# Seven small rearrangements at the start, the end and the seams of a three-layer fp32 kernel

### What does this kernel compute?

```python
# layer 0: x comes from DRAM, is normed and projected to q, k, v
qkv = rmsnorm(x, attn_norm) @ attn_w_in                    # 1024 -> 3 x 1024
...
# every layer: h @ w1 -> square(relu) -> @ w2              # 1024 -> 4096 -> 1024
h = h + square(relu(rmsnorm(h, mlp_norm) @ w1)) @ w2
...
# latent attention of the third layer: 8 heads, q and k of 128 + 64 (rotated) values,
# the rotated key part comes from one shared key
s = einsum('bqhd,bkhd->bhqk', q, k) * scale                # D = 192
s = where(key_pos <= q_pos, s, -1e30)
...
# end: p is (256, 256), x is (256, 1024)
out = x + sigmoid(rms_norm(x, norm_ple) @ w_ple_gate) * (p @ w_ple)
```

### What was edited?

- x is loaded in three parts (columns 0 to 255, 256 to 511, 512 to 1023) instead of two. The first weight unit is split and multiplied in two halves. Two turns of x move behind that unit, the dummy matmuls go from 6 + 4 + 4 to 8 + 2 + 2, and the first group splits its units 2 ahead instead of 5.
- The last group, pg1, goes by token tile: tile 0 with 512 columns, tile 1 with 256, and tile 1 with the other 256 (in a bank of score), each over all eight chunks. Its activation, product, addition and store follow per part.
- p is loaded earlier, and turned and split in group bm0 instead of in the last MLP, which loses a wait for that split.
- In the MLP loop, the first unit of the up product waits for each of its two PSUM pairs by itself; the cleared banks of score are cleared after unit 0 of the first up product.
- The rotated keys get a tile with 128 rows for each head, zeros in the rows of the other head (one memset on GpSimd), so that the rotated score product has 128 rows instead of 64. Each of the two key turns is copied by two instructions of 64 rows instead of one of 128.

```diff
-        group(f"pg{n}", w["w_ple_gate_2"], n * HALF, HALF, "x7", DC, 2, 0)
+        group(f"pg{n}", w["w_ple_gate_2"], n * HALF, HALF, "x7", DC, 2 + n, 0)
...
     split("moT", pairs)
+    split("pT", [2])
     split("mixT", pairs)
     split("x6", pairs)
-    split("pT", [2])
...
-            lk_t = sb("lk_t", [MLA_H // 2, S], scope=ph)
+            lk_t = sb("lk_t", [MLA_H, S], scope=ph)
...
+        TAIL = [(0, slice(0, HALF), group_ps("pg1")[:, 0, :]), (1, slice(0, S), group_ps("pg1")[:, 1, 0:S]),
+                (1, slice(S, HALF), score[:, 0, 0:S])]
...
-                cols = slice(n * HALF, (n + 1) * HALF)
+                cols = (slice(0, S), slice(S, HALF), slice(HALF, D))[n]
...
-                    if k == 0:
-                        load_x(1)
+                    if k < 2:
+                        load_x(k + 1)
...
# TensorE, dense group
+                    if k == 0:
+                        pe.wait_ge(lo_half, 1)
+                        for tt in range(TT):
+                            rows = slice(tt * P, (tt + 1) * P)
+                            product(ps[:, tt, :], hi[:, 0, rows], lo[:, 0, rows], w_hi[:, 0, 0:HALF],
+                                    w_lo[:, 0, 0:HALF], True, False)
+                        pe.wait_ge(lo_ready, 1)
+                        for tt in range(TT):
+                            rows = slice(tt * P, (tt + 1) * P)
+                            last = product(ps[:, tt, :], hi[:, 1, rows], lo[:, 1, rows], w_hi[:, 0, HALF:],
+                                           w_lo[:, 0, HALF:], False, False)
+                        last.then_inc(unit_used, 1)
+                        return
...
# TensorE, MLP
                         if u == 0:
+                            pe.wait_ge(up_summed, at(h - 1, it, 2))
+                            up_unit(k, 0, [0])
                             pe.wait_ge(up_summed, at(h, it, 2))
-                        up_unit(k, u, range(2)).then_inc(unit_used, 1)
+                            up_unit(k, 0, [1]).then_inc(unit_used, 1)
+                        else:
+                            up_unit(k, u, range(2)).then_inc(unit_used, 1)
...
+                        if u == 0:
+                            clear(1)
                         if u in slots:
                             slots[u]()
-                    if last_split:
-                        pe.wait_ge(turn_dve, turn[last_split]["dve_end"])
...
                 up_first(k0)
-                for n in range(2):
-                    for tt in range(TT):
-                        pe.matmul(down[n][:, tt, :], zeros[:, 0:P], zeros[:, :], start=True, stop=False)
+                clear(0)
...
-            warm(6)
+            warm(8)
...
             x_turn(0, 0)
-            warm(4)
+            warm(2)
             x_turn(0, 2)
-            warm(4)
-            x_turn(0, 4)
+            warm(2)
...
-            dense("q0", {0: lambda: x_turn(0, 6), 1: bias_slot})
+            dense("q0", {0: lambda: (x_turn(0, 4), x_turn(0, 6)), 2: bias_slot})
...
# TensorE, scores of the latent attention
-                rows = slice(ROPE * (h % 2), ROPE * (h % 2 + 1))
+                if h == 0:
+                    pe.wait_ge(lk_zeroed, 1)
                 for cols, q, k in ((WIDE, slice(P, S), slice(0, S)), (TALL, slice(0, P), slice(0, P))):
                     o = score[:, h % 2, cols]
                     pe.matmul(o, lq_n[:, h, q], lk_n[:, h, k], start=True, stop=False)
-                    last = pe.matmul(o, lq_t[rows, h // 2, q], lk_t[rows, h // 2, k], start=False, stop=True)
+                    last = pe.matmul(o, lq_t[:, h // 2, q], lk_t[:, h, k], start=False, stop=True)
...
-            dense("bm0")
+            dense("bm0", {1: p_turn})
...
-            dense("pg1")
+            g = groups["pg1"]
+            open_pair("pg1")
+            wait_source("x7", DC - 1)
+            for tt, cols, out in TAIL:
+                rows = slice(tt * P, (tt + 1) * P)
+                for k, c0, n in g["units"]:
+                    pe.wait_ge(lo_ready, k + 1)
+                    for j in range(n):
+                        c = c0 + j
+                        at = slice(j * HALF + cols.start, j * HALF + cols.stop)
+                        last = product(out, a_hi[:, c, rows], a_lo[:, c, rows], w_hi[:, k % RING, at],
+                                       w_lo[:, k % RING, at], c == 0, c == DC - 1)
+                last.then_inc(tail_done, 1)
...
# VectorE, rotated keys
+                    wait_turn(dve, name)
+                    dve.wait_ge(lk_zeroed, 1)
+                    dve.tensor_copy(lk_t[0:ROPE, 4 * b:4 * b + 4:2, :], bank[0:ROPE, :, :])
+                    dve.tensor_copy(lk_t[ROPE:P, 4 * b + 1:4 * b + 4:2, :], bank[ROPE:P, :, :]).then_inc(turn_dve, 1)
...
# GpSimd, after the load of the bias
+            pool.memset(lk_t[:, :, :], 0.0).then_inc(lk_zeroed, 1)
...
-            pool.wait_ge(x_ready, x_version(6))
+            pool.wait_ge(turn_filled, turn["roT.14"]["index"] + 1)
```

More of the change, by code:

```diff
@@ L465, in build @@
         turn_dve = sem("turn_dve")
-        x_loaded = [sem(f"x_loaded{i}") for i in range(2)]
+        x_loaded = [sem(f"x_loaded{i}") for i in range(3)]
+        hi_half = sem("hi_half")
+        lo_half = sem("lo_half")
         fgain_t_loaded = sem("fgain_t_loaded")
@@ L545, in build @@
         l_exped = sem("l_exped")
+        lk_zeroed = sem("lk_zeroed")
         l_reced = sem("l_reced")
@@ L551, in build @@
         out_ready = sem("out_ready")
+        tail_done = sem("tail_done")
         out_stored = sem("out_stored")
@@ L693, in _ @@
                     load_down(w2, k + 60, FF // HALF - 1)
-            for n in range(2):
-                for tt in range(TT):
[L696 to L699, removed]
+            parts = [(tt, 0, HALF) for tt in range(TT)] + [(tt, HALF + c.start, HALF + c.stop) for tt, c, _ in TAIL]
+            for i, (tt, c0, c1) in enumerate(parts):
+                sp.wait_ge(out_ready, i + 1)
+                sp.dma_start(out[0, tt * P:(tt + 1) * P, c0:c1], gate[:, tt, c0:c1]).then_inc(out_stored, 16)
+            sp.wait_ge(out_stored, 16 * len(parts))
         @block.tensor
@@ L747, in x_turn @@
                 if v == 0:
-                    pe.wait_ge(x_loaded[c // 4], 16)
+                    pe.wait_ge(x_loaded[min(c // 2, 2)], 16)
                 elif v == 5:
@@ L785, in dense, with mlp @@
                 run_group(name, unit, slots, part)
-            def mlp(m, source, slots, last_slot, last_split=None):
+            def mlp(m, source, slots, last_slot):
                 k0 = mlps[m]
@@ L817, in up, with clear @@
                         if u == 0:
+                            pe.wait_ge(up_summed, at(h - 1, it, 2))
+                            up_unit(k, 0, [0])
                             pe.wait_ge(up_summed, at(h, it, 2))
-                        up_unit(k, u, range(2)).then_inc(unit_used, 1)
+                            up_unit(k, 0, [1]).then_inc(unit_used, 1)
+                        else:
+                            up_unit(k, u, range(2)).then_inc(unit_used, 1)
+                def clear(n):
+                    for tt in range(TT):
+                        pe.matmul(down[n][:, tt, :], zeros[:, 0:P], zeros[:, :], start=True, stop=False)
                 def up_first(k):
@@ L1193, in _, with p_turn @@
             dense("br1")
-            dense("bm0")
+            def p_turn():
+                pe.wait_ge(p_loaded, 16 * TT)
+                transposed("pT.0", chunks_of(p_sb, 0, 2))
+            dense("bm0", {1: p_turn})
             def mix_turn(c):
@@ L1203, in _ @@
             dense("wo1", {2: lambda: (x_turn(6, 0), x_turn(6, 2))}, slice(1, 4))
[L1205 to L1209, removed]
+            mlp(2, "x6", {0: lambda: (x_turn(6, 4), x_turn(6, 6))},
+                lambda: (x_turn(7, 0), x_turn(7, 2)))
             for n in range(2):
@@ L1338, in _ @@
             split_turn("x0.0")
-            split_until(0)
+            act.wait_ge(landed[0], 16)
+            act.activation(w_hi[:, 0, 0:HALF], raw[:, 0, 0:HALF], ACT.Copy).then_inc(hi_half, 1)
+            act.activation(w_hi[:, 0, HALF:], raw[:, 0, HALF:], ACT.Copy).then_inc(hi_ready, 1)
+            split_to[0] = 1
             split_turn("x0.2")
@@ L1386, in copy_heads @@
                         .then_inc(turn_act, 1)
-            split_turn("x0.4")
-            dense("q0", {0: lambda: split_turn("x0.6"), 1: lambda: x_squares(0)}, ahead=AHEAD_0)
+            dense("q0", {0: lambda: (split_turn("x0.4"), split_turn("x0.6")), 1: lambda: x_squares(0)}, ahead=2)
             act.wait_ge(rstd_ready, 1)
@@ L1644, in _ @@
             dense("br1")
-            dense("bm0")
+            dense("bm0", {1: lambda: split_turn("pT.0")})
             dense("bm1", {2: lambda: split_turn("mixT.0"), 3: lambda: split_turn("mixT.2")})
@@ L1653, in _ @@
             x_squares(6)
-            mlp(2, lambda: split_turn("pT.0"))
+            mlp(2)
             split_until(groups["pl0"]["units"][0][0] + 3)
```

(36 more changed lines are left out.)

### What did one profiled run look like?

The page is one execution under the profiler, slowest core; times in us unless marked ns, Lnnn a source line. Parts: engine busy times, 40 slices in busy tenths (PEclk is TensorE's granted clock), DMA queues, the critical chain, the costliest instruction groups (busy, mean ns, idle before and its releaser), DMA issues.

```text
span 1186.1 us, 15870 instructions
## 1 busy us (share of the span) xinstructions
PE 1166.3 (98%) x5716; PEld 960.1 (81%) x5716; DVE 747.9 (63%) x1004; ACT 624.5 (53%) x967; POOL 63.4 (5%) x76
## 2 busy tenths in 40 slices
PE   9999999999999999999999999999999989999997
PEld 6787788888878878888888887777888878888886
DVE  6877656556584756546578788444745666566564
ACT  6686544444558555435465555547653454354343
POOL 3001000000000100000040051000000000000000
PEclk9999999999999999999999999999999999999999
DMA  8543455556555555555466655433555546555552
GB/s 288 191 139 120 164 185 195 184 187 193 151 155 159 160 178 194 185 187 194 156 198 202 183 157 151 126 105 113 173 180 185 187 133 201 189 195 184 189 169 79
DMA packets 94754, 203.44 MB, mean 172 GB/s; under 512 B 7853, under 2 KB 10309, under 8 KB 94704
## 3 DMA queue, kind: packets, MB, share of 16 engines
q1 hardware_dynamic: 93216, 199.61, 52.8%
q0 software_dynamic: 1184, 3.04, 0.8%
q10 hardware_dynamic: 304, 0.14, 0.0%
HBM read 201.70 MB, written 1.06 MB: 171 GB/s over the span
## 4 chain that ended last, share of the span: by engine, by line
PE 93%; DVE 3%; ACT 1%; DMA 1%; POOL 1%; issue 0%; ACTq 0%
PE pair L711 17%; PE pair L713 17%; PE pair L712 17%; PE turn_ps L808 8%; PE pair L808 7%; PE turn_ps L810 4%; PE score L713 4%; PE score L712 4%; PE score L711 4%; PE pair L810 4%; PE turn_ps L739 3%; DVE w_lo L1686 1%; PE score L1121 1%; DVE a_both L1704 1%; PE score L1120 1%; DMA raw<-in_mlstm_w_in 0%
## 5 line engine op out<-in xcount | busy, mean ns | idle before, releaser
L1686 DVE TENSOR_TENSOR w_lo<-raw,w_hi 128x1024 fp32r<-128x1024 f32 (+2 forms) x381 | 457.5, 1225 | 185.7 <-ACT w_hi L1243 184.5
L1243 ACT ACTIVATE w_hi<-raw 128x1024 fp32r<-128x1024 f32 (+2 forms) x381 | 390.9, 1048 | 219.9 <-DMA raw<-in_mlp_w 63.1
L711 PE MATMUL pair<-w_hi,a_both 128*128 128x512 f32 (+2 forms) x544 | 219.3, 403 | 2.3 <-ACT lat_sb L1288 1.4
L713 PE MATMUL pair<-w_hi,a_both 128*128 128x512 f32 (+2 forms) x544 | 210.7, 387 | 0.0
L712 PE MATMUL pair<-w_lo,a_both 128*128 128x512 f32 (+2 forms) x544 | 210.0, 386 | 0.0
L808 PE MATMUL pair<-a_both,w_hi 128*128 128x512 f32 x384 | 143.6, 399 | 1.6 <-DVE up_sum L1732 1.6
L808 PE MATMUL turn_ps<-a_both,w_hi 128*128 128x512 f32 x384 | 142.9, 397 | 1.8 <-DVE p_lo L1702 1.8
L711 PEld LDWEIGHTS pair<-w_hi,a_both 128*128 128x128 f32 x544 | 102.2, 188 | 23.4 <-ACT lat_sb L1288 1.7
L713 PEld LDWEIGHTS pair<-w_hi,a_both 128*128 128x128 f32 x544 | 102.1, 188 | 21.2
L712 PEld LDWEIGHTS pair<-w_lo,a_both 128*128 128x128 f32 x544 | 102.4, 188 | 19.3 <-issue 1.2
L810 PE MATMUL turn_ps<-a_both,w_lo 128*128 128x256 f32 x384 | 107.6, 280 | 0.0
(11 more groups left out here) (377 smaller groups left out, 1646.2 us busy)
## 6 DMA issues: line engine op xcount, KB each, us to landing
raw<-in_mlp_w SPq DMA_DIRECT2D x128, 512.0 KB, 3.3
raw<-in_w_in SPq DMA_DIRECT2D x64, 512.0 KB, 3.6
raw<-in_w_up SPq DMA_DIRECT2D x32, 512.0 KB, 3.5
raw<-in_w_down SPq DMA_DIRECT2D x32, 512.0 KB, 3.2
raw<-in_attn_w_in SPq DMA_DIRECT2D x24, 512.0 KB, 4.6
raw<-in_mlstm_w_in SPq DMA_DIRECT2D x24, 512.0 KB, 3.8
raw<-in_w_br SPq DMA_DIRECT2D x16, 512.0 KB, 3.8
raw<-in_attn_w_out SPq DMA_DIRECT2D x8, 512.0 KB, 3.7
```

Source lines behind the costliest of these rows:

```text
L711: pe.matmul(o, hi, whi, start=start, stop=False)
L713: return pe.matmul(o, lo, whi, start=False, stop=stop)
L1243: act.activation(w_hi[:, k % RING, 0:n], raw[:, k % RING, 0:n], ACT.Copy).then_inc(hi_ready, 1)
L1686: dve.tensor_tensor(w_lo[:, k % RING, 0:n], raw[:, k % RING, 0:n], w_hi[:, k % RING, 0:n], ALU.subtract).then_inc(lo_ready, 1)
```

### How fast was the old version?

| | before |
|---|---|
| time, median of 3 runs (lowest, highest) | 1187.05 us (1186.71, 1188.63) |
| profiled execution, its own time | 1187.84 us |
| its span | 1186.1 us |
| TensorE matmul busy | 1166.3 us, 98% |
| VectorE, ScalarE, GpSimd busy | 747.9, 624.5, 63.4 us |
| DMA | 203.44 MB, mean 172 GB/s |
| chain that ended last | TensorE 93%, VectorE 3%, ScalarE, DMA and GpSimd 1% each |
| first six dummy matmuls (bf16, 512 columns) | 1.31 to 4.05 us, about 0.44 us apart |
| first real product (unit 0), then unit 1 | start at 10.88 and 14.09 us |
| 24 fp32r matmuls of 256 columns (gates of the mLSTM) | start from 318.3 to 321.1 us, 0.12 us apart |
| last matmul | starts at 1179.14 us |

### What happened to the run time?

Change in run time: -1.4%.

| | before | after |
|---|---|---|
| median (lowest, highest) | 1187.15 us (1186.71, 1188.63) | 1170.82 us (1169.92, 1172.54) |
| ratio, 95% interval | | 0.9855 (0.9841 to 0.987) |
| profiled execution, its own time; its span | 1187.84; 1186.1 us | 1172.54; 1170.8 us |
| TensorE matmul busy | 1166.3 us, 98% | 1159.2 us, 99% |

A forecast was written before the change was run, and what follows sets the result against it. TensorE, busy for 98% of the span, was taken to bound the kernel almost everywhere. The terms 5.5 + 1.8 + 1.2 + 2.4 + 1.0 = 11.9 us gave 1175.2 us, 8 in 10 within 1171.5 to 1180.

The forecast's parts named there:

- the seam of the MLP: Waits for up_sum in three MLPs, 1.6 us: half a unit fills some, with the cleared banks moved; 1.2 us less.
- The scores: Second attention's scores: full 128 rows in place of 64 should give 0.69 us a head, 5.5 us for eight.
- The wait for p: TensorE's wait for p_lo: falls away since p is turned far earlier, 1.8 us less.
- The end: Last activation to last addition: 2.65 us less with a 256-column part, 0.25 us back for 256-column matmuls; net 2.4 us.
- The opening: Kernel start: half a unit multiplied about 1.5 us earlier, second unit perhaps at 13.1 for 14.09 us; 1.0 us less.
- The danger named: First two groups: fewer dummy matmuls leave TensorE slow through 96 matmuls, 19 us more, about 1194 us; slower given 0.02.

### Why was the prediction right or wrong?

The direction was right and the size was not: 11.9 us were forecast, 16.3 us measured (1187.15 to 1170.82 us), 15.3 us between the profiled executions. 1170.82 us lies below the stated range, 1171.5 to 1180 us. **The main cause of the outcome is that a score product of the latent attention uses 128 rows instead of 64: with only that undone the kernel took 1177.41 us, 6.6 us more.** The step that failed is the term for the seam of the MLP, the place between its first up product and the next one; other terms missed by less, and one gain had no term.

**The scores: 5.5 us forecast, 6.2 us in the trace.** The term compared a head's 1.99 us with retention scores of the same columns and full rows, 1.30 us. The head then took 1.23 us, 0.76 us less, eight times. The mechanism was left open; the runs narrow it to the changes of row count. With the 64-row products of a head moved side by side, a head has two changes between 128 and 64 rows instead of four, and it took 1.62 us: 0.19 us a change. The weight load of TensorE shows where the time goes. At each change it starts only with its own matmul; in the kernel before it is idle for 0.33 us ahead of it where the products have 256 columns:

```profile
770.70 0.29 PEld L1121 LDWEIGHTS score<-lk_t,lq_t 64*128 64x128 f32 x2 [0.33 <-issue]
770.70 0.70 PE L1121 MATMUL score<-lk_t,lq_t 64*128 64x256 f32 x2
```

In the kernel after, the same load starts at 767.12 us, 0.22 us ahead of its matmul at 767.34 us, under the product before it:

```profile
767.12 0.40 PEld L1146 LDWEIGHTS score<-lk_t,lq_t 128*128 128x128 f32 x2
```

The scores of layer 0 are all of 64 rows, and the eight matmul instructions of one head take from 44.67 to 45.53 us, 0.86 us, in the trace after:

```profile
44.67 0.71 PE L956 MATMUL score<-da_k,da_q 64*128 64x256 f32 x4
45.21 0.40 PE L957 MATMUL score<-da_k,da_q 64*128 64x128 f32 x4
45.53 0.50 PE L717 MATMUL pair<-w_hi,a_both 128*128 128x512 f32 x1
```

They are no like comparison, since they take the two halves of the rows in turn and start in pairs 0.01 to 0.02 us apart (44.67 and 44.69, 44.99 and 45.01 us). They do show that many 64-row products in a row carry no such cost each. By the Trainium skill, TensorEngine Tiling (Array Packing), Key Properties, a change of the tiling mode, and not merely of the tile, drains TensorE. The 0.19 us a change measured here, and the pairs of layer 0, which change only the half, agree with that.

**The seam of the MLP: 1.2 us forecast, 3.8 us between the two traces (1.25, 1.24 and 1.31 us), 3.2 to 4.2 us by the runs that undid it. This step failed.** Before, four dummy matmuls that clear PSUM stood between the first up product and the next one, and TensorE then waited 0.5 us for VectorE's sum. The term counted that wait, 1.6 us over three MLPs, and took three quarters of it. But in the first MLP TensorE did no product from 138.54 (the clears) to 140.12 us, 1.58 us, and the sum it waited for is that of the second half only:

```profile
138.54 0.61 PE L872 MATMUL pair<-zeros 128*128 128x512 bf16 x2
...
140.12 0.50 PE L808 MATMUL pair<-a_both,w_hi 128*128 128x512 f32 x1 [0.53 <-DVE up_sum L1732]
```

In the kernel after, the up product starts right behind the clear, without a wait:

```profile
138.46 0.38 PE L846 MATMUL pair<-zeros 128*128 128x512 bf16 x1
138.48 0.58 PE L827 MATMUL pair<-a_both,w_hi 128*128 128x512 f32 x1
```

With the wait split, TensorE goes on with the first half at once, so that the clears no longer hide in a wait either; moving two of them into an earlier wait (0.47 us for x, at the turn inside the same MLP) then pays too. The edits don't add: by the traces of the first MLP the moved clears alone bring nothing, the halved wait alone 0.8 us, both 1.1 to 1.4 us. With one wait for both sums and the clears moved, the kernel took 1174.45 us, and TensorE waited 0.96 us instead of 0.53; with the clears back and the wait halved 1171.15 us; with both undone 1175.51 us, 4.7 us over the changed kernel. The executions of each of these kernels spread over 1 to 2.5 us, so the medians don't rank the single edits surely. What should have been counted is the time from the last useful product to the next one.

**The wait for p: 1.8 us forecast, about 2.6 us.** The 1.84 us wait for p_lo is gone. The turn of p also had stood behind a 0.76 us wait for its PSUM bank, which the forecast left out. Its own 0.44 us reappears in group bm0 (there the lead over the kernel before falls from 9.50 to 9.03 us), and leaves the MLP, so it cancels. This is from the two traces; no run undid it.

**The end: 2.4 us forecast, 2.7 us.** From the last matmul's start to the end of the span it was 6.96 us and is 3.87. The matmuls of 256 columns come 0.12 us apart, as the gates of the mLSTM had shown, and from the start of p's product to the last matmul 0.43 us were added for 0.25 forecast.

**The opening: 1.0 us forecast, 0.3 us.** The first product starts at 8.75 us for 10.88, the second unit at 12.38 for 14.09, 1.7 us earlier. But the third unit lands no earlier: before, its split began at 12.87 us without a wait for the DMA, and after, it waits 2.73 us for the DMA, until 13.30 us. It stands ahead of the split of x that the third product needs, so TensorE waits 1.10 us, until 16.46 us. The forecast stopped its count at the second unit. With the two splits turned round the wait was 0.79 us for the weights instead, the product started at 16.15 us, and the kernel took 1170.33 us, the same as without.

**Not forecast: 0.9 us at the latent projection.** The wait for lat_sb fell from 1.43 to 0.54 us, which no edit aims at. GpSimd's chain of six tiny operations for the norm runs beside VectorE's weight splits there. One of them took 1.14 us before and 0.19 us after:

```profile
614.67 1.14 POOL L2432 TENSOR_TENSOR msx<-msx,means 128x2 f32<-128x2 f32 x1
```

```profile
611.77 0.19 POOL L2488 TENSOR_TENSOR msx<-msx,means 128x2 f32<-128x2 f32 x1
```

VectorE had four splits in a row there before (611.03 to 615.76 us) and three after (608.13 to 611.61 us), so that this operation came behind them. The Trainium skill, GPSIMD Engine Reference, Specifications, says that GpSimd shares its SBUF interfaces with VectorE and contends with VectorE's instructions of two SBUF inputs; the splits are such, and the durations agree. The gain isn't safe: in the kernel with the opening's splits turned, which leads the changed one by 0.4 us in layer 0, the same wait is 1.5 us, with four splits in a row again. That contention is the reason was read from durations and not isolated by a run.

The danger named, that fewer dummy matmuls leave TensorE slow through two groups, did not come: matmuls of 512 columns come 0.23 us apart from 8.75 us on. The memset and the split key copies cost nothing that the trace shows: the wait for lq_t is 1.0 us in both.

Against the forecast the seam brought 2.6 us more between the two traces, p 0.8, the scores 0.7, the end 0.3 and the latent projection 0.9 us; the opening brought 0.7 us less, 0.5 us were lost at two places between the latent projection and the scores, and 0.8 us in the third MLP, where the same matmuls ran at the slower of two paces (last section). That gives 15.2 of the 15.3 us.

### What carries over to other kernels?

- A short product with fewer rows among full ones pays for each change of row count, 0.19 us here, besides its columns. Zeros in the other rows, where the columns stay the same, took this away; putting two such products side by side halved it.
- At a seam, count from the last useful instruction to the next one, fillers included, and not only the wait that the profile lists: a filler and a wait hide one another, so edits to them must be priced together.
- Something that starts earlier gains only up to the next landing that did not move. Follow the forecast to the first unit whose data come no sooner; here it was the third.

### What did the runs show of the hardware that was not expected?

The up product of an MLP step, the same 64 matmuls, has two paces in one execution. In the kernel with the opening's splits turned, it took 11.30 us in one step of the first MLP and 11.10 us in the next, and so on in turn:

```profile
160.35 0.39 PE L827 MATMUL pair<-a_both,w_hi 128*128 128x512 f32 x1
...
171.65 0.40 PE L717 MATMUL pair<-w_hi,h_hi 128*128 128x512 f32 x1
...
182.65 0.39 PE L827 MATMUL pair<-a_both,w_hi 128*128 128x512 f32 x1
...
193.75 0.39 PE L717 MATMUL pair<-w_hi,h_hi 128*128 128x512 f32 x1
```

In the first MLP of the kernel before and of the changed kernel every step behind the first took 11.30 us. In the changed kernel's profiled execution all three MLPs did so, and with the clears put back none of the three. So an MLP with the same instructions takes 175.0 to 175.2 us or 175.7 to 175.9 us from turn to turn in the traces of the kernels that keep the changed seam, which makes up to 2.3 us over three of them, with the granted clock at 1.00. Why is open. It may be one reason why medians here differ by about 1 us from what the rows add up to; only the profiled executions show the pace.
